# One token tile of layer 0's product-key stage is computed from fetched table rows

**Profile.** The page is one execution under the profiler, slowest core; times in us unless marked ns, Lnnn a source line. Parts: engine busy times, 40 slices in busy tenths (PEclk is TensorE's granted clock), DMA queues, the critical chain, the costliest instruction groups (busy, mean ns, idle before and its releaser), DMA issues.

```text
span 4489.7 us, 55654 instructions
## 1 busy us (share of the span) xinstructions
PE 4074.0 (91%) x21188; PEld 3279.3 (73%) x21188; DVE 2725.2 (61%) x4440; ACT 1759.3 (39%) x2521; POOL 248.4 (6%) x326
## 2 busy tenths in 40 slices
PE   7799989887999696799999999999996789999998
PEld 4567756456877554688888888888885689998776
DVE  3456862235588675488788624444446669975665
ACT  2235741123467222234444522222222334664443
POOL 0000000000000080000000000000000400110000
PEclk9799999767999888899999999999998889999999
DMA  5356975323589201144554656656652046788885
GB/s 182 115 177 241 324 264 166 94 75 114 187 314 334 74 8 33 54 152 162 196 174 170 220 195 190 197 186 201 192 162 65 8 158 211 237 278 272 272 267 178
DMA packets 362569, 796.42 MB, mean 177 GB/s; under 512 B 28960, under 2 KB 185168, under 8 KB 355904
## 3 DMA queue, kind: packets, MB, share of 16 engines
q1 hardware_dynamic: 335808, 681.43, 46.8%
q0 software_dynamic: 23328, 107.36, 6.2%
q10 hardware_dynamic: 3168, 4.07, 0.3%
HBM read 691.05 MB, written 101.71 MB: 177 GB/s over the span
## 4 chain that ended last, share of the span: by engine, by line
PE 74%; DVE 15%; DMA 5%; ACT 3%; issue 2%; ACTq 0%; DVEq 0%; SPq 0%; POOLq 0%
PE bank L635 63%; DVE split_lo L1306 5%; PE bank L732 4%; DMA weight<-in_moe_gate_up 4%; PE bank L1108 2%; ACT split_hi L2200 2%; PE bank L686 2%; PE bank L695 1%; DVE arena L1798 1%; ACT arena L2255 1%; DVE x_cols_lo L1800 0%; PE bank L1191 0%; DMA weight<-in_moe_w_down 0%; DVE small L1336 0%; DVE arena L1329 0%
## 5 line engine op out<-in xcount | busy, mean ns | idle before, releaser
L1306 DVE TENSOR_TENSOR split_lo<-weight,split_hi 128x1024 fp32r<-128x1024 f32 x1002 | 1209.6, 1219 | 903.3 <-ACT split_hi L2200 899.1
L2200 ACT ACTIVATE split_hi<-weight 128x1024 fp32r<-128x1024 f32 x1002 | 1048.8, 1054 | 1078.2 <-PE bank L635 918.8
L635 PE MATMUL bank<-split_hi,rounded 128*128 128x512 f32 x3712 | 1176.5, 393 | 9.6 <-DVE rounded L2130 5.3
L635 PE MATMUL bank<-x_cols_hi,split_hi 128*128 128x256 f32 (+1 forms) x2400 | 818.8, 341 | 34.2 <-DVE split_lo L1306 34.2
L635 PEld LDWEIGHTS bank<-split_hi,rounded 128*128 128x128 f32 x3712 | 697.5, 188 | 191.8 <-DVE rounded L2130 42.9
L635 PE MATMUL bank<-x_cols_lo,split_hi 128*128 128x256 f32 (+1 forms) x2400 | 808.5, 337 | 0.0
L635 PE MATMUL bank<-x_cols_hi,split_lo 128*128 128x256 f32 (+1 forms) x2400 | 807.9, 337 | 0.0
L635 PE MATMUL bank<-split_lo,rounded 128*128 128x512 f32 x1856 | 723.8, 390 | 0.0
L635 PEld LDWEIGHTS bank<-x_cols_hi,split_hi 128*128 128x128 f32 x2400 | 462.7, 193 | 80.4 <-issue 36.0
L635 PE MATMUL bank<-split_hi,x_cols_hi 128*128 128x512 f32 (+4 forms) x1296 | 455.9, 352 | 68.7 <-DVE split_lo L1306 63.7
L635 PEld LDWEIGHTS bank<-x_cols_hi,split_lo 128*128 128x128 f32 x2400 | 461.7, 192 | 46.1
(11 more groups left out here) (325 smaller groups left out, 3397.3 us busy)
## 6 DMA issues: line engine op xcount, KB each, us to landing
weight<-in_moe_gate_up SPq DMA_DIRECT2D x256, 512.0 KB, 4.9
weight<-in_peer_u_t SPq DMA_DIRECT2D x256, 512.0 KB, 3.7
weight<-in_peer_v SPq DMA_DIRECT2D x256, 512.0 KB, 3.6
weight<-in_moe_w_down SPq DMA_DIRECT2D x128, 512.0 KB, 5.1
weight<-in_w_mod SPq DMA_DIRECT2D x96, 512.0 KB, 4.5
act_both<-arena POOLq DMA_DIRECT2D x64, 512.0 KB, 3.2
weights_both<-arena POOLq DMA_DIRECT2D x32, 1024.0 KB, 4.5
arena<-weights_both SPq DMA_DIRECT2D x16, 2048.0 KB, 12.3
```

The source lines that it names most:

```text
L635: said = tensor.matmul(o, lhsT, rhs, start=(first and i == 0), stop=(last and i == len(pairs) - 1))
L1306: vector.tensor_tensor(lo, w, hi.bitcast(F32), ALU.subtract).then_inc(*V.mark(("split", tile)))
L2200: scalar.activation(parts_of(tile)[0], shaped(weight_of(tile), tiles[i][1]), ACT.Copy).then_inc(*S.mark(("split_hi", tile)))
```

**Timings so far.**

| what | value |
|---|---|
| measured, three runs | 4489.02 us median, 4486.47 to 4490.73 |
| the profiled execution | 4491.06 us, span 4489.7 us, mean granted TensorE clock 0.939 |
| TensorE busy | 4074.0 us (91%) |
| VectorE busy | 2725.2 us (61%) |
| ScalarE busy | 1759.3 us (39%) |
| all transfers | 796.42 MB, 177 GB/s over the span |
| layer 0 product keys, first phase | about 1912 to 2690 us |
| the same, second phase | about 2690 to 3388 us |

**Reference program.**

```python
PEER_HEADS, PEER_KEYS, PEER_QDIM, PEER_TOPK = 8, 128, 128, 16     # tables: 128 * 128 rows of 1024

def peer(h, w_pq, sub_keys, u_tab, v_tab):
    B, T, D = h.shape
    q = (h @ w_pq).reshape(B, T, PEER_HEADS, 2, PEER_HALF)
    s = jnp.einsum('bthcd,hckd->bthck', q, sub_keys).astype(jnp.float32)
    top_s, top_i = lax.top_k(s, PEER_TOPK)
    cand = top_s[..., 0, :, None] + top_s[..., 1, None, :]
    best_s, best_j = lax.top_k(cand.reshape(B, T, PEER_HEADS, PEER_TOPK * PEER_TOPK), PEER_TOPK)
    i1 = jnp.take_along_axis(top_i[..., 0, :], best_j // PEER_TOPK, axis=-1)
    i2 = jnp.take_along_axis(top_i[..., 1, :], best_j % PEER_TOPK, axis=-1)
    expert = i1 * PEER_KEYS + i2
    w = jax.nn.softmax(best_s, axis=-1)
    ...
        u = jnp.take(u_tab, ec, axis=0)
        act = jax.nn.gelu(jnp.einsum('cd,ced->ce', hc, u), approximate=False)
        v = jnp.take(v_tab, ec, axis=0)
        return jnp.einsum('ce,ced->cd', (act * wc).astype(h.dtype), v)
```

**Change tried.** In layer 0 the fourth token tile (the second half of x) leaves the dense products, so that 384 tokens are left there. Its search runs first; its 128 chosen rows per token, by row number, are fetched by 256 indirect transfers of 128 rows of 4 KB (128 from u, then 128 from v). VectorE multiplies each set of u rows with the token rows and sums (a dot product per partition), ScalarE applies GELU, and VectorE adds each set of v rows, scaled, to a sum. 80 fetches belong to the first phase, 176 to the second. The queries and scores still cover 512 tokens. The gates of both streams are made in the second phase, not ahead of the first. The u table is also passed in with its rows as they are.

```diff
-STEP = {2: 2.0, 4: 4.2}
+STEP = {2: 2.0, 3: 3.9}
...
+    APART = {"both0": 3}
+    FIRST_FETCHES = 80
+    FETCHES = [(table, s) for table in "uv" for s in range(HT)]
...
+        b.apart = APART.get(name)
+        b.skip = 0 if b.apart is None else 1
+        b.T = b.ALL - b.skip * P
         b.NTT, b.PER_TILE = b.T // P, P // TB
+        b.search = [b.apart] * b.skip + list(range(b.NTT))
         b.BATCHES = b.T // TB
...
+        b.gate_rows = [arena[:, room.top + i * D:room.top + (i + 1) * D] for i in range(len(PEERS[name][1]))]
         b.act = [room([AT_ONCE, b.T]) for _ in range(3)]
-        kept = room.top
+        b.index, b.apart_w, b.dots = room([HT], U32), room([HT]), room([HT])
+        b.q, b.keys = room([b.ALL // P, PEER_H, P]), room([PEER_H, PEER_K])
+        b.score = room([NS, PEER_K])
+        kept = room.top - D
...
+        b.apart_rows, b.apart_sum = (arena[:, i * D:(i + 1) * D] for i in range(2))
+        queries = [b.q[:, t].rearrange("p h n -> p (h n)") for t in range(b.ALL // P)]
+        b.fetch_first = [b.apart_sum] + [queries[t] for t in b.search[0:2]]
+        b.fetch_then = [queries[t] for t in b.search] + [b.keys.rearrange("p h k -> p (h k)"), flat_score[:, 0:D]]
...
 
     pe = {name: peer_buffers(name) for name in PEERS}
+    def fetched(b, n):
+        m, ring = (n, b.fetch_first) if n < FIRST_FETCHES else (n - FIRST_FETCHES, b.fetch_then)
+        old = n - len(ring) if m >= len(ring) else None
+        if m == 0 and n:
+            old = n - 1
+        return ring[m % len(ring)], old
+    def fetched_in_second(i):
+        return min(len(FETCHES), FIRST_FETCHES + -(-(len(FETCHES) - FIRST_FETCHES) * (i + 1) // (PEER_K - 4)))
...
-                    said = product3(psum[o][:, 0:b.T], [(chunk_parts(section, j, k, slice(i * P, (i + 1) * P)),
-                                                         at(b.cols, slice(None), k)) for k in range(KD)])
+                    said = product3(psum[o][:, 0:b.ALL], [(chunk_parts(section, j, k, slice(i * P, (i + 1) * P)),
+                                                           at(b.both_cols, slice(None), k)) for k in range(KD)])
                     said.then_inc(*T.mark(("filled", "pq", name, j, i), *(chunk_done(section, j) if i else ())))
-                if j == 0:
-                    for i, (stream, _, _) in enumerate(PEERS[name][1]):
-                        spread_gate(b.gate_diag[i], i, name, "p", stream)
+            for h in range(2 * b.skip):
+                claim(6 + h, "apart rows", name, h)
+                for k in range(4 * h, 4 * h + 4):
+                    said = product(psum[6 + h][:, (k - 4 * h) * P:(k - 4 * h + 1) * P],
+                                   [(c[:, k, b.T:b.ALL].bitcast(F32), ident[:]) for c in b.both_cols])
...
-                                             b.q[half:half + DH, h, t * P:(t + 1) * P], b.keys[half:half + DH, h, :],
+                                             b.q[half:half + DH, b.search[t], h, :], b.keys[half:half + DH, h, :],
...
+        def gates_beside(i, name, l, streams):
+            b = pe[name]
+            for n, (stream, _, number) in enumerate(streams):
+                if i == GATES_AT + 4 * n:
+                    gate_diagonal(b.gate_diag, l, number, 5 * KD, name, "p", stream)
+                if i == GATES_AT + 4 * n + 2:
...
+                    for h in range(2):
+                        copy_out(b.gate_rows[n][:, h * 512:(h + 1) * 512], psum[h][:, :], "gate", name, "p", stream, h)
...
+            def tile_apart(t):
+                then().scalar_tensor_tensor(out=b.dots, in0=b.chosen[:, 0, :], scalar=float(PEER_K), in1=b.chosen[:, 1, :],
+                                            op0=ALU.mult, op1=ALU.add).then_inc(*V.step())
+                then().tensor_copy(b.index, b.dots).then_inc(*V.step())
+                then().tensor_copy(b.apart_w, b.best.rearrange("p h k -> p (h k)")).then_inc(*V.mark(("index", name)))
+                reached("index")
+                indexed.append(now[0])
+                reached("slotted", t)
+                yield 0.8
+            def take_fetched(n):
+                (table, s), rows = FETCHES[n], fetched(b, n)[0]
+                w = b.dots[:, s:s + 1]
+                if n == 0:
+                    vector.wait_ge(*after("read", "apart rows", name, 1))
+                    vector.wait_ge(*after("index", name))
+                if table == "v" and s % PEER_TOP == 0:
+                    g = slice(s, s + PEER_TOP)
+                    vector.wait_ge(*after("dots gelu", name, s // PEER_TOP))
+                    then().tensor_tensor(b.dots[:, g], b.dots[:, g], b.apart_w[:, g], ALU.mult).then_inc(*V.step())
+                vector.wait_ge(*after("fetched", name, n))
+                if table == "u":
+                    vector.tensor_tensor_reduce(rows, rows, b.apart_rows, 1.0, 0.0, ALU.mult, ALU.add, w).then_inc(
+                        *V.mark(("taken", name, n)))
+                elif s == 0:
+                    then().tensor_scalar(b.apart_sum, rows, w, None, ALU.mult).then_inc(*V.mark(("taken", name, n)))
+                else:
+                    then().scalar_tensor_tensor(out=b.apart_sum, in0=rows, scalar=w, in1=b.apart_sum, op0=ALU.mult, op1=ALU.add
+                                                ).then_inc(*V.mark(("taken", name, n)))
+                reached("taken", n)
...
+                for t in range(len(b.search)):
+                    old = t - b.skip - 1
+                    yield from tile_keys(t, tile_hots(old, 0, 2) if old >= 0 else (), tile_hots(old, 2, half) if old >= 0 else ())
+                    if old >= 0:
+                        yield from tile_hots(old, half, half + 2)
+                    yield from tile_slots(t) if t >= b.skip else tile_apart(t)
+                    if old >= 0:
+                        yield from tile_hots(old, half + 2, b.PER_TILE)
...
-            while now[0] < PEER_K or cost is not None:
+            cost, taken, ready = 0.0, 0, None
+            while now[0] < PEER_K or cost is not None or ready is not None and taken < FIRST_FETCHES:
                 if now[0] <= PEER_K:
                     feed(section, now[0])
                 spent = 0.0
+                if ready is None and indexed and now[0] >= indexed[0] + 3:
+                    ready = now[0]
+                if ready is not None and taken < FIRST_FETCHES * (now[0] + 1 - ready) / (PEER_K - ready) and taken < FIRST_FETCHES:
+                    take_fetched(taken)
+                    taken += 1
+                    spent += 1.3
                 while cost is not None and spent < STEP[b.NTT]:
                     cost = next(work, None)
                     spent += cost or 0.0
...
+                gates_beside(i, name, l, streams)
+                while b.skip and taken < fetched_in_second(i):
+                    take_fetched(taken)
+                    taken += 1
+                now[0] += 1
+            if b.skip:
+                rows = streams[b.apart // NT][1][:, b.apart % NT, :]
+                gate = b.gate_rows[b.apart // NT]
+                then().tensor_tensor(b.apart_sum, b.apart_sum, gate, ALU.mult).then_inc(*V.step())
+                then().tensor_tensor(rows, rows, b.apart_sum, ALU.add).then_inc(*V.step())
...
+            def gelu_dots(g):
+                dots = b.dots[:, g * PEER_TOP:(g + 1) * PEER_TOP]
+                scalar.wait_ge(*after("taken", name, (g + 1) * PEER_TOP - 1))
+                scalar.activation(dots, dots, ACT.Gelu).then_inc(*S.mark(("dots gelu", name, g)))
...
+            tables = {"u": A["peer_u_rows"], "v": A["peer_v_2"].rearrange("l e d -> (l e) d")}
+            def fetch(n):
+                (table, s), (place, old) = FETCHES[n], fetched(b, n)
+                if n == 0:
+                    gpsimd.wait_ge(*after("index", name))
+                    gpsimd.wait_ge(*after("filled", "score", name, 0, 1, 1))
+                if n == 2:
+                    gpsimd.wait_ge(*after("filled", "score", name, 1, 1, 1))
+                if n == FIRST_FETCHES:
+                    gpsimd.wait_ge(*after("picked", name, len(b.search) - 1))
+                    gpsimd.wait_ge(*after("filled", "score", name, len(b.search) - 1, 1, 1))
+                if old is not None:
+                    gpsimd.wait_ge(*after("taken", name, old))
+                at_place = n % 3 if n < FIRST_FETCHES else 3 + (n - FIRST_FETCHES) % len(b.fetch_then)
+                said = events.note(f"fetched{at_place}", 16, ("fetched", name, n))
+                gpsimd.indirect_dma_start(place, None, tables[table][:, :], bass.IndirectOffsetOnAxis(ap=b.index[:, s:s + 1], axis=0)
+                                          ).then_inc(said[0], 16)
+            def fetch_step(n):
+                old = fetched(b, n)[1]
+                found = (step_of(name, "index") if n < 2 else step_of(name, "scored", 1, 1) if n < FIRST_FETCHES
+                         else step_of(name, "chosen", len(b.search) - 1))
```

(106 more changed lines are left out.)

**Predicted.** With TensorE relieved, VectorE's steps were to bound the first phase (135 us saved) and transfers the second (40 saved): 4489 - 135 - 40 is 4314, plus 10 for waits, predicted as 4325 us, 8 in 10 between 4245 and 4415.

**After the run.** Change in run time: -6.0%.

The changed kernel takes 4216.24 us (median of 4 runs, 4213.51 to 4218.96) against 4487.75 us for the kernel before beside it: a ratio of 0.9398, with a 95% interval of 0.9381 to 0.9414, or 271.5 us less. The forecast was 4325 us, in a range of 4245 to 4415: the direction is right, the gain much larger than forecast.

A forecast was written before the change was run, and what follows sets the result against it.

The forecast's parts named there:

- VectorE's share of each step: First phase: a split plus 3.9 us of other work, 5.1 us for about 118 steps; 645 us expected, 135 saved.
- the price of the transfers in the second phase: Second phase: transfers bind at about 5.0 us a key, 2.9 for table, activations and weights plus 2.1 for fetches.
- The extra for imperfect filling: Second phase: imperfect filling lifts about 5.0 us a key to 5.1 to 5.2, giving 655 us, 40 saved.
- The strongest way to the other side: Second phase: fetched rows hold transfer engines twice as long, 2.9 us a set; phase 900 us, kernel about 4560 us.
- The 10 us added for VectorE's waits on late fetches: Whole kernel: 10 us added to 4314 because VectorE, working in order, waits on late fetches.
- The moved gates: Gates made in the second phase: together with the last adds, worth a microsecond or two.

**Why the prediction was wrong in size and right in direction.**

Terms used here: the first phase of the stage multiplies the tokens with the u table, the second with the v table, each in 128 steps, one per key (a tile of 128 table rows, 512 KB). A fetched set is one indirect transfer of 128 chosen rows, and a take is VectorE's work on one set.

**What made the kernel faster.** TensorE was the limit in both phases of the stage, and the change takes a quarter of its matmul columns away. With those columns given back, and all fetches and VectorE's work on them kept, the kernel took 4469.3 us against 4216.2 with them gone and 4484.5 before the change. So 253 of about 270 us are TensorE's columns. Most of the rest fits the 16 of 64 batches of matmuls for the dense weights that are gone: with the columns given back the first phase was 16.5 us shorter than before. No run takes these batches by themselves.

**The first phase was forecast well.** The forecast gave it 645 us, 135 saved, with VectorE's share of each step (a split and 3.9 us of other work) as the limit. It took 639.3 us, 133 saved. With the takes narrowed to 32 columns it took 615.6, with the fetches left out it stayed at 639.2: the price of the tile there is VectorE's work and not its transfers. The stronger form of that reason, that VectorE alone sets the phase, is not borne out. Narrow takes cut VectorE's busy time in the phase from 595 to 517 us, and only 24 us came back, with TensorE then busy 599 of 616. The forecast had 610 us of work for VectorE and 575 for TensorE; measured were 595 and about 600, so that the two lay closer than it took them to be, and that the figure came out within 6 us is in part luck.

**The step that failed is the price of the transfers in the second phase.** The forecast said that they bind, at 5.0 us a key, and that only 40 of the some 170 us that TensorE gives back would be kept: 655 us for the phase. It took 567.5, and 132 were kept. The gap of 92 us between the two gains is most of the miss of 109; another 10 are waits that were added and not needed. The kind of limit was right and its size was not: with TensorE at a third of its work and VectorE's takes narrowed, the transfers alone took 539.9 us, 4.22 us a key. The forecast's 5.0 us for 128 keys are 640. Both terms of the 5.0 were too large:

- For the table, activations and weights the forecast had 2.9 us a key, worked out from the share of time in which the queue was busy (308 GB/s while busy in the kernel before). With no fetches and TensorE at a third, the same loads took at most 2.68 us a key, 343 GB/s at a share of 99.7%, and beside the fetches the queue carried 359 GB/s while busy. Busy time divided by bytes was no fixed price: it fell as the load rose.
- For the fetches it had 2.1 us a key, from streams of 4 KB rows at 356 GB/s while busy. They added 1.54 us a key (197 us for 128 keys) in the runs, by the difference with and without them, and up to about 1.85 by an estimate, if the loads without them could also have gone at 388 GB/s and VectorE (busy 311 of 343 us) held them back. The two queues together carried 388 GB/s over 480 us of the phase, above what the forecast took for either. A small part of the 2.1 is arithmetic: it is 1.42 sets a key, but 176 sets are 1.375 for each of 128 keys, which is 2.0 us.

The extra for imperfect filling, from 640 to 655 us, was on the contrary too small: the phase took 28 us more than the transfers alone.

The Trainium skill, Perfetto Trace Analysis, section "Identifying the Most-Contended Engine", says that for DMA the HBM utilization (the bytes moved per second against a peak) is to be used instead of occupancy, since 16 DMA engines make occupancy misleading. This case agrees: a share of 62.4% went with 193 GB/s before the change, and 103% with 382 GB/s after it, so that 1.65 times the share carried 1.98 times the bytes.

The Trainium skill, DMA: Bandwidth & Descriptors, section "Bandwidth", gives each core roughly 358 GB/s when both cores of an HBM domain stream, and marks its higher measured rates as those of a single core. This case agrees for a single core: 388 GB/s over 480 us. No run here has both cores streaming. The same section of the Trainium skill, under "Where 436 GB/s comes from", also has the HBM side bind transfers between HBM and SBUF at about 358 GB/s. There the measurement on this single core decides otherwise.

**What is left above TensorE's floor.** With no fetches and narrow takes the second phase took 529.7 us. Fetches with narrow takes made it 558.8, full takes without fetches 535.7, both 567.5. Two limits that lie close together (540 us of transfers, 530 of TensorE) cost 29 us more than TensorE alone and 19 more than the transfers alone; full takes cost 6 to 9 on top. The traces show where the 29 us are: TensorE sat idle 22.8 us where it had 2.8, and was busy 9 us longer for the same matmuls, at a mean granted clock of 0.98 where it had 1.00. ScalarE, which splits the v tiles, waited 53 us for their loads with the fetches and never without them. TensorE in its turn waited 22.5 us, in 7 waits, for the weighted activations that VectorE rounds, where it had waited 2.5. That a late v tile holds up ScalarE, then VectorE in its fixed order, then TensorE is the likely reading and no run isolates it.

**The strongest way to the other side did not occur.** It had each fetched set holding the transfer engines for 2.9 us, which would have given 900 us for the phase. A set cost 1.12 us by difference, about 1.35 by the estimate above, where the forecast's own price from streamed 4 KB rows was 1.47: the scattered rows were no dearer here.

**Small terms.** The 10 us added for VectorE's waits on late fetches were not needed: in the first phase the fetches cost 0.3 us. The moved gates were forecast at a microsecond or two: from the issue of the stage's first weights to the first GELU it is 136.0 us before the change and 133.6 after (131.9 to 134.7 in six other executions with the gates moved), which fits. By 9 us the two executions already differ before the stage, in code that did not change.

**What to carry to other kernels.**

Don't turn a queue's busy share at part load into a capacity: the byte rate of a stretch in which the transfers are pressed, or a run in which the other engines' work is cut, gives the price, and here the forecast's 5.0 us a key stood against 4.22 measured. When several resources come out close together, work out each one's own floor first (here 540 us for transfers, 530 for TensorE) and leave room above the largest; here the phase took 567 us, 5% more. Work that moved from TensorE to VectorE and the transfers cost nothing while TensorE was still full: with TensorE's old columns given back the second phase took 700.1 us against 699.7 before the change, with all fetches and takes in it. One such run shows both that the added work hides and what the removed work is worth.

**What the runs showed that was not expected.**

- Two queues together carried more than one did alone. With TensorE at a third of its work and no fetches, the loads of one queue held a mean of 343 GB/s over 300 us at a share of 99.7%, though single slices of 7.5 us reached 413; with the fetches on GpSimd's queue beside them 388 GB/s went through over 480 us, at shares of 59.6% and 44.6%.
- The load of a v tile of 512 KB took 12.3 us from issue to landing in the full second phase (median, 2600 to 3060 us) against 3.5 before (2700 to 3300 us), and the phase still ran only 7% above the 530 us that it took without fetches and with narrow takes. The kernel has five buffers for such tiles; that they hid most of the delay is likely and was not tried, and ScalarE still waited 61 us for these loads.
- An indirect transfer of 128 rows kept GpSimd busy 1259 ns on average for u rows and 1336 for v, against 533 ns for a plain one in the kernel before. With 256 of them GpSimd's busy time rose from 248 to 581 us, 14% of the span.
